# A two-layer transformer block on one core: conditioning pieces one block later, a third piece in four blocks, and reduction rounds spread over four blocks

**Profile.** How to read it: one execution, slowest core, us unless ns; L and a number is a source line. 1 busy time by engine, 2 the same in 40 slices (tenths; PEclk the granted TensorE clock), 3 DMA queues, 4 the chain that set the end, 5 groups by cost and what they waited for, 6 DMA issues and landing times.

```text
span 1188.4 us, 13540 instructions
## 1 busy us (share of the span) xinstructions
PE 1109.0 (93%) x5156; PEld 833.6 (70%) x5162; DVE 829.2 (70%) x1532; ACT 462.5 (39%) x797; POOL 12.0 (1%) x30
## 2 busy tenths in 40 slices
PE   5999999989979899999989999999888898999998
PEld 1678887755456578887767888776545666888877
DVE  1787786687688866676386777757768787756544
ACT  2543333212257553344244433422114664534431
POOL 4000000000000000000000000000000000000000
PEclk9999999999989999999989999999999799999999
DMA  9799986574522179787428998963564120976732
GB/s 357 270 389 369 331 305 235 194 199 119 178 71 72 36 267 327 274 279 248 148 68 315 371 353 309 322 225 124 135 213 142 34 72 10 317 232 205 235 118 71
DMA packets 153460, 253.70 MB, mean 213 GB/s; under 512 B 9638, under 2 KB 128052, under 8 KB 145204
## 3 DMA queue, kind: packets, MB, share of 16 engines
q1 hardware_dynamic: 152692, 251.53, 61.7%
q10 hardware_dynamic: 704, 1.30, 0.3%
HBM read 251.76 MB, written 1.05 MB: 213 GB/s over the span
## 4 chain that ended last, share of the span: by engine, by line
PE 74%; DVE 15%; DMA 6%; ACT 2%; issue 2%; SPq 1%; DVEq 0%; ACTq 0%
PE ps L604 11%; PE ps L602 11%; PE ps L603 11%; PE ps L709 7%; PE ps L623 6%; PE ps L627 6%; PE ps L625 6%; DMA ada<-in_ada_w_dram 6%; PE ps L585 4%; PE ps L614 2%; PE ps L730 2%; DVE wlo L1369 2%; DVE h L1392 1%; DVE tlo L1398 1%; DVE sq L1391 1%
## 5 line engine op out<-in xcount | busy, mean ns | idle before, releaser
L602 PE MATMUL ps<-wh,uh 128*128 128x512 f32 x640 | 252.6, 395 | 0.0
L604 PE MATMUL ps<-wlo,uh 128*128 128x512 f32 x640 | 249.5, 390 | 0.0
L603 PE MATMUL ps<-wh,ul 128*128 128x512 f32 x640 | 249.2, 389 | 0.0
L1369 DVE TENSOR_TENSOR wlo<-wide,wh 128x1024 fp32r<-128x1024 f32 x176 | 207.6, 1220 | 11.6 <-ACT wh L1012 10.4
L1012 ACT CAST wh<-wide 128x1024 fp32r<-128x1024 f32 x176 | 175.9, 1050 | 2.3 <-DMA wide<-in_ffn_w_in_dram 2.3
L1463 DVE TENSOR_TENSOR fa<-fs,ps 128x512 f32<-128x512 f32 x44 | 30.3, 688 | 203.5 <-ACT fs L1043 203.2
L1043 ACT ACTIVATE fs<-ps 128x512 f32<-128x512 f32 x44 | 26.3, 597 | 344.7 <-PE ps L604 330.0
L623 PE MATMUL ps<-th,fh 128*128 128x512 f32 x352 | 140.6, 400 | 0.0
L604 PEld LDWEIGHTS ps<-wlo,uh 128*128 128x128 f32 x640 | 120.1, 188 | 25.6
L627 PE MATMUL ps<-tlo,fh 128*128 128x512 f32 x352 | 138.0, 392 | 0.0
L625 PE MATMUL ps<-th,fl 128*128 128x512 f32 x352 | 137.6, 391 | 0.0
(11 more groups left out here) (286 smaller groups left out, 1218.8 us busy)
## 6 DMA issues: line engine op xcount, KB each, us to landing
wide<-in_ffn_w_in_dram SPq DMA_DIRECT2D x176, 512.0 KB, 5.3
ada<-in_ada_w_dram SPq DMA_DIRECT2D x60, 1024.0 KB, 7.8
tall<-in_ffn_w_out_dram SPq DMA_DIRECT2D x44, 1024.0 KB, 6.4
wide<-in_w_in_dram SPq DMA_DIRECT2D x14, 1024.0 KB, 7.9
tall<-in_w_out_dram SPq DMA_DIRECT2D x8, 1024.0 KB, 8.0
ada<-in_ada_w_dram SPq DMA_DIRECT2D x16, 512.0 KB, 6.0
wide<-in_c_cmp_w_dram SPq DMA_DIRECT2D x4, 1024.0 KB, 10.3
wide<-in_w_in_dram SPq DMA_DIRECT2D x4, 832.0 KB, 8.1
```

The costliest lines, as they stand in the source:

```text
L602: mm(o, uh[:, k, rows_], wh[:, hsl, :, k, :], start=(k == 0), stop=False, skip_group_check=True)
L603: mm(o, ul[:, k, rows_], wh[:, hsl, :, k, :], start=False, stop=False, skip_group_check=True)
L604: i = mm(o, uh[:, k, rows_], wlo[:, s, :, k, :], start=False, stop=(k == KD - 1), skip_group_check=True)
L1369: tt(wlo[:, n % 2, :, ks, :], raw, wh[:, (n + 1) % 2, :, ks, :].bitcast(F32), ALU.subtract)\
```

**Timings so far.**

| what | value |
|---|---|
| time before, median of 3 runs | 1192.97 us (1188.93 to 1194.72) |
| profiled execution: its own time, its span | 1190.18 us, 1188.4 us |
| TensorE (PE) busy | 1109.0 us, 93% of the span |
| VectorE (DVE) busy | 829.2 us, 70% |
| ScalarE (ACT) busy | 462.5 us, 39% |
| one low half of wide / tall on VectorE (L1369 / L1398) | 1220 ns / 1219 ns, 176 / 104 of them |
| one conditioning piece on VectorE (L1380, 128x2048) | median 2345 ns |
| one gated product on VectorE (L1463) | 688 ns |
| one `ada` load, issue to landing | median 7.8 us (1 MB), 6.0 us (0.5 MB) |
| DMA over the span; highest of 40 slices | 213 GB/s; 389 GB/s |
| chain that ended last | PE 74%, DVE 15%, DMA 6%, ACT 2%, issue 2%, SP queue 1% |

**Computes.**

```python
D_MODEL, SEQ, DEPTH, D_FF = 1024, 256, 2, 2816

def swiglu(u, w_in, w_out):
    gate, up = jnp.split(u @ w_in, 2, axis=-1)
    return (jax.nn.silu(gate) * up) @ w_out

cond = jax.nn.silu(c)
for l in range(DEPTH):
    mod = (cond @ ada_w[l] + ada_b[l]).reshape(bsz, 9, 1, dm)     # ada_w[l]: 1024 x 9216
    sh1, sc1, g1, sh2, sc2, g2, sh3, sc3, g3 = [mod[:, i] for i in range(9)]
    u = rms_norm(h, norm_g[l, 0]) * (1.0 + sc1) + sh1
    h = h + 0.5 * g1 * swiglu(u, ffn_w_in[l, 0], ffn_w_out[l, 0])
    u = rms_norm(h, norm_g[l, 1]) * (1.0 + sc2) + sh2
    h = h + g2 * hybrid_mixer(u, ...)
    u = rms_norm(h, norm_g[l, 2]) * (1.0 + sc3) + sh3
    h = h + 0.5 * g3 * swiglu(u, ffn_w_in[l, 1], ffn_w_out[l, 1])
```

**Change tried.** The pieces of a feed-forward come one block later on VectorE: the first is taken at the end of block 1 instead of block 0. Blocks 3 to 6 have three pieces instead of two, so that 22 of the 24 pieces of a first feed-forward are taken inside it, where 20 were, and two instead of four remain for the mixer. In the order of the loads a block's pieces stand partly after its first wide half and partly behind its tall load, where they stood after each wide half. The rounds stand one after block 7, two each in blocks 8 and 9, and one in block 10 on TensorE, where they stood two each in blocks 8, 9 and 10; on VectorE the first of a block's rounds stands ahead of the low halves of the tall rows, and round 5 stays at the end. Between the two layers, the first two wide roundings and low halves of the next layer move ahead of the last block's activation split.

```diff
--- before.py
+++ after.py
@@ -91,9 +91,12 @@
 ADAW = 2 * DM
 ADA_F0, ADA_F1 = 3 * KD, 2 * KD
 ADA_L = ADA_F0 + ADA_F1
-F0_PIECES = [(0, 1), (2, 3), (4, 5), (6, 7), (8, 9), (10, 11), (12, 13), (14, 15), (16, 17), (18, 19), (20, 21)]
+ADA_MID = {2: (1,), 3: (3,), 4: (6,), 5: (9,), 6: (12,), 7: (15,), 8: (17,), 9: (19,), 10: (21,)}
+ADA_END = {1: (0,), 2: (2,), 3: (4, 5), 4: (7, 8), 5: (10, 11), 6: (13, 14), 7: (16,), 8: (18,), 9: (20,)}
+ADA_IN_HALF = {2: (3,), 3: (5,), 4: (8,), 5: (11,), 6: (14,), 7: (17,), 8: (19,), 9: (21,)}
+ADA_IN_END = {0: (0, 1), 1: (2,), 2: (4,), 3: (6, 7), 4: (9, 10), 5: (12, 13), 6: (15, 16), 7: (18,), 8: (20,)}
 ROUNDS = (6, 6)
-ROUND_AT = {NPAIR - 3: (0, 1), NPAIR - 2: (2, 3), NPAIR - 1: (4, 5)}
+ROUND_AT = {NPAIR - 4: (None, 0), NPAIR - 3: (1, 2), NPAIR - 2: (3, 4), NPAIR - 1: (5, None)}
 NB = NPAIR
 ROW_HI = {0: 2, 1: 3, 2: 4, 3: 5, 4: 6, 5: 7, 6: 9, 7: 10}
 ROW_LO = {0: 3, 1: 4, 2: 5, 3: 6, 4: 7, 5: 8, 6: 10, 7: 11}
@@ -415,6 +418,13 @@
                 k, e = (n // 2, n % 2) if n < 2 * KD else (n - 2 * KD, 2)
                 fill_ada(ada_at(l, 0, n), ADAW, ada_w[l, k * P:(k + 1) * P, ADAW * (e + 1):ADAW * (e + 2)])
 
+            def ada_piece(l, f, n):
+
+                if f == 0:
+                    ada_f0(l, n)
+                elif n < 2 * KD:
+                    ada_f1(l, n // 2, n % 2)
+
             def ada_f1(l, k, e):
 
                 rows_ = slice(k * P, (k + 1) * P)
@@ -437,13 +447,13 @@
                     for c in range(2):
                         if b + 2 < NB:
                             ffn_wide(l, f, b + 2, c)
-                        if f == 0:
-                            for n in F0_PIECES[b][c:c + 1]:
-                                ada_f0(l, n)
-                        elif b < KD:
-                            ada_f1(l, b, c)
+                        if c == 0:
+                            for n in ADA_IN_HALF.get(b, ()):
+                                ada_piece(l, f, n)
                     if b + 1 < NB:
                         ffn_tall(l, f, b + 1)
+                    for n in ADA_IN_END.get(b, ()):
+                        ada_piece(l, f, n)
                     if b == 2 and f == 0:
                         if l:
                             sp.wait_ge(h_ready, norm_at(l - 1, 2, 3))
@@ -671,15 +681,15 @@
                 gate_up_first(l, f)
                 for b in range(1, NB):
                     gate_up(l, f, b)
-                    todo = [r for r in ROUND_AT.get(b, ()) if r < rounds]
+                    early, late = [r if r is not None and r < rounds else None for r in ROUND_AT.get(b, (None, None))]
                     down(l, f, b - 1, ((0, 0), (0, 1)))
-                    if todo:
-                        mod_round(l, f, todo[0])
+                    if early is not None:
+                        mod_round(l, f, early)
                     if b in (1, NB - 1):
                         turn_f(l, f, b)
                     down(l, f, b - 1, ((1, 0), (1, 1)))
-                    if todo:
-                        mod_round(l, f, todo[1])
+                    if late is not None:
+                        mod_round(l, f, late)
                     if 1 < b < NB - 1:
                         turn_f(l, f, b)
                 down(l, f, NB - 1)
@@ -1046,9 +1056,12 @@
                             round_wide(l, f, b + 1, c)
                     for a in range(2):
                         round_tall(l, 2 * f, 2 * b + a)
+                    if b == NB - 1 and f == 1 and not last:
+                        for c in range(2):
+                            round_wide(l + 1, 0, 0, c)
                 round_f(l, f, NB - 1)
                 if f == 1 and not last:
-                    for c in range(4):
+                    for c in range(2, 4):
                         round_wide(l + 1, 0, 0, c)
 
             def copy_proj(l, chunk):
@@ -1438,7 +1451,7 @@
             def ffn(l, f, last=False):
                 j = 2 * f
                 rounds = 2 if last else ROUNDS[f]
-                pieces = F0_PIECES if f == 0 else [(2 * b, 2 * b + 1) for b in range(KD)] + [()] * 3
+                pieces = 3 * KD if f == 0 else 2 * KD
                 if l or f:
                     scale_rows(l, j)
                 modulate(l, j, uf, range(4))
@@ -1455,8 +1468,8 @@
                     if b + 1 < NB:
                         for c in range(2):
                             rest_wide(l, f, b + 1, c)
-                    if b:
-                        for n in pieces[b - 1][1:]:
+                    for n in ADA_MID.get(b, ()):
+                        if n < pieces:
                             ada_step(l, f, n)
                     dve.wait_ge(silu_ready, ff_at(l, f, b, 1, 2))
                     g = gu_bank(b, 0)
@@ -1464,20 +1477,22 @@
                     if b + 1 < NB:
                         for c in range(2, 4):
                             rest_wide(l, f, b + 1, c)
+                    early, late = [r if r is not None and r < rounds else None for r in ROUND_AT.get(b, (None, None))]
+                    if early is not None and early < 5:
+                        mod_round(l, f, early)
                     for a in range(2):
                         rest_tall(l, j, 2 * b + a)
-                    for r in ROUND_AT.get(b, ()):
-                        if r < min(rounds, 5):
-                            mod_round(l, f, r)
-                    if b < NB - 1:
-                        for n in pieces[b][0:1]:
+                    if late is not None:
+                        mod_round(l, f, late)
+                    for n in ADA_END.get(b, ()):
+                        if n < pieces:
                             ada_step(l, f, n)
+                    if b == NB - 1 and f == 1 and not last:
+                        for c in range(2):
+                            rest_wide(l + 1, 0, 0, c)
                 rest_f(l, f, NB - 1)
                 if rounds == 6:
                     mod_round(l, f, 5)
-                if f == 1 and not last:
-                    for c in range(2):
-                        rest_wide(l + 1, 0, 0, c)
                 if f == 0:
 
                     V.tensor_copy(latg[:, 0:2], vt[:, 0, bass.ds(l * 2 + 56, 2)])
@@ -1506,7 +1521,7 @@
                 for hf in range(2):
                     dve.wait_ge(mod_ps, rounds_at(l, 0, ROUNDS[0] + hf))
                     gate_part(1, hf, 2 + hf).then_inc(mod_red, 1)
-                for n in range(F0_PIECES[NB - 1][0], 3 * KD):
+                for n in range(3 * KD - 2, 3 * KD):
                     ada_step(l, 0, n)
                 dve.wait_ge(s_small, (l + 1) * 160)
 
```

**Estimate beforehand.** TensorE, busy for 93% of the span, was taken as the bound, with its idle time to win: 6.2 + 4 + 3.5 + 1 = 14.7 us, less 3 us for late pieces, giving 1181 us, between 1173 and 1190.

**Outcome.** Run time went down by 1.6%.

The changed kernel takes 1171.01 us (median of 4 executions, 1165.02 to 1175.27); the kernel before took 1190.95 us beside it (1188.31 to 1194.72). The ratio is 0.984, 95% interval 0.980 to 0.987: faster by 16 to 23 us. The profiled execution of the changed kernel took 1165.02 us, its fastest, at a granted clock of 0.987; the one before had 1190.18 us at 0.978.

What follows compares the result with a forecast made beforehand.

Steps and rivals of the forecast that it cites:

- The stall of block 1: Start of three feed-forwards: transposes of block 0's activations wait behind the first conditioning piece; all 6.2 us should go.
- The rounds' waits of 5.6 us: Six reduction rounds: spread singly, odd ones ahead of the low halves, they should lose some 4 of 5.6 us.
- Taking 3 us back from the sum: Blocks 3 to 6 of a first feed-forward: VectorE and loads nearly full, so 3 us deducted for late pieces.
- The forecast's rival: Two buffers can't turn three pieces a block; eight blocks lose about 2 us each, near 1195 us; slower 0.06.
- 15.7 of a block's 17 us: Blocks 3 to 6 of a first feed-forward: VectorE's subtractions, three pieces and small products fill about 15.7 us.
- The mixers: Two pieces instead of four ahead of the lat norm in each mixer: 3.5 us gained over two layers.
- The seam between the layers: Between the layers: moving two low halves of the next layer ahead of the residual gains perhaps 1 us.

**Why the prediction was wrong.**

The main cause of the gain is three waits of TensorE on VectorE that the change takes away: in block 1 of three feed-forwards for a gated product that stood behind the second conditioning piece (6.2 us), at the rounds for VectorE's sums (5.6 us), and in the mixers for the norm of the first projection (the lat norm), which stood behind four pieces on VectorE (3.5 us, of which 1.6 remain, for a copy of ScalarE). With the first two pieces, the rounds and the mixer's four pieces put back together the kernel took 1189.35 us, against 1190.7 for the kernel before and 1171.0 for the changed one: 18 of the 20 us. What these waits don't cover is in part the granted clock (last item). The direction and the places were forecast; the size was not: about 12 us were expected, and 19.9 came.

- **The stall of block 1, forecast at 6.2 us, was right in size and wrong in its cause.** The prediction held that at the start of three feed-forwards the product of block 0 stood behind the first piece; it was the product of block 1 and the second piece. With the first piece alone put back the kernel took 1169.0 us and had no such wait; with the second put back as well 1175.7 us, and 6.7 us of wait. VectorE's order was: low half of a tall row, piece 1, the low half of block 0's activations, two low halves of a wide row, piece 2, product of block 1. The piece directly ahead of the product, whose load landed at 62.5 us, was the one to name. In block 1 only half a down product (12 matmuls) stands ahead of the transposes that need the product, so a late product is felt soon. The Trainium skill's page "PSUM — Partial Sum Buffer", section "Engine vs sequencer instructions", says that VectorE's queue is strictly first in, first out. The trace agrees: the product's input was written by ScalarE before, and it started 0.1 us after the piece's end, at 63.90 us.
- **The rounds' waits of 5.6 us were to lose only some 4 us; that was too small.** All of it went: no wait of a round is left, and over blocks 3 to 10 the lead (how much earlier a block's gated product starts than in the kernel before) grows by 6.0 us in the four feed-forwards together. With the rounds put back it grows by 0.0, and the same 3.1 and 2.5 us of wait return. In the first of the changed kernel's double-round blocks VectorE has the first sum done by 181.4 us, ahead of the tall low halves, and TensorE asks for the bank at 183.0 us; a discount on a wait that the profile before names needs a new wait that can be named as well, and there was none.
- **Taking 3 us back from the sum for pieces that land late was the step that failed most plainly.** The pieces do land late. Between the products of blocks 3 and 4 of the first feed-forward VectorE stood idle 2.31 and 2.60 us for two of them, and 3.6 of the 3.8 us of lead that the product of block 3 had were gone at that of block 4:

```profile
102.81 2.35 DVE L1393 SCALAR_TENSOR_TENSOR acc<-ada,cond,acc 128x2048 f32<-128x2048 f32 x1 [2.31 <-DMA ada<-in_ada_w_dram]
...
110.75 2.35 DVE L1393 SCALAR_TENSOR_TENSOR acc<-ada,cond,acc 128x2048 f32<-128x2048 f32 x1 [2.60 <-DMA ada<-in_ada_w_dram]
113.20 0.69 DVE L1476 TENSOR_TENSOR fa<-fs,ps 128x512 f32<-128x512 f32 x1
```

```profile
114.03 0.60 PE L624 MATMUL ps<-cst,fa 128*128 128x128 f32 x4
```

  But in blocks 2 to 9 the whole down product (24 matmuls, 5.4 us) stands between a block's gate and up products and its transposes, and the product at 113.20 us was done at 113.89, just ahead of them. Over the blocks with three pieces (start:end and length in us, busy us of PE, PEld, DVE, ACT, POOL, granted clock, DMA share, GB/s) TensorE has no gap at all:

```profile
60.00:165.00 105.00, 105.00 (x475) 86.72 (x474) 86.20 (x67) 44.42 (x51) 0.00 (x0) 1.00 1.03 372
```

  So the right price was 0 us in the changed kernel. The forecast's rival, VectorE falling behind in eight blocks with TensorE waiting for it, did not happen, but the margin is thin: this block came within 0.2 us of a wait, with four pieces left to each mixer one product in such a block came 0.3 us late for TensorE, and with the first two pieces put back two came 0.25 and 0.6 us late. The slack to compare a delay with is the time until the consumer's turn on TensorE, not VectorE's load, which the forecast put at 15.7 of a block's 17 us. The Trainium skill's page "DMA: Bandwidth & Descriptors", section "Bandwidth", gives 425 GB/s for a load of 16 MB on a single core. The 372 GB/s over these 105 us lie below that; whether more was to be had is not shown, as the row has the DMA engines' share at 1.03.
- **The mixers, where two pieces ahead of the lat norm instead of four were to give 3.5 us, were oversized.** TensorE's wait at the lat norm went from 3.5 to 1.6 us in two mixers, since a copy of ScalarE ends it now; over the whole first mixer the lead grew by 1.0 us. With four pieces put back the median rose by only 1.3 us, which the spread doesn't resolve.
- **The seam between the layers, where moving two low halves was to give 1 us, gave 3.3 us of lead in the profiled pair,** 2.1 of them by the clock: from the second layer's first transposes to the end of its block 0 products TensorE took 15.3 us before and 13.2 after. TensorE's idle time ahead of the second layer's first transposes fell from 3.65 to 1.86 us, and behind it the kernel before ran at 0.88 of the clock over 28 us, the changed one at full clock:

```profile
600.00:628.00 28.00, 24.27 (x106) 18.95 (x106) 22.43 (x50) 9.12 (x21) 0.00 (x0) 0.88 0.10 36
```

```profile
590.00:615.00 25.00, 22.93 (x110) 17.22 (x109) 20.56 (x47) 9.24 (x20) 0.00 (x0) 1.00 0.11 41
```

  The move of the low halves that was credited with it isn't needed for it: with the move undone the time stayed at 1171.0 us and the wait was 2.14 us, and with the rounds put back and the move kept the wait was 1.86 us. Either part takes most of it away.
- **The clock was not in the sum.** Over 55 executions of the eight kernels, span times (1 - granted clock) gives the time lost to the lower clock: 27.0 us on average before (21 executions), 22.5 us after (4). Within each kernel an execution with 1 us more of it is 0.59 us longer. By that, an estimate, 2.6 us of the mean difference of 20.3 us are clock (4.5 us if each lost us counted whole) and 17.6 us are not; and at equal clock the parts put back cost 6.7 us (two pieces), 6.2 us (rounds) and 2.3 us (mixer), together 15.2, and 17.4 us when put back at once. TensorE's idle time in the profiled executions was 79.3 us before, 79.7 us with the three parts put back and 66.3 us in the changed kernel, or 64.6 us without the 1.7 us by which one wait in its first mixer was longer than in every other run. So some 15 of the 20 us are waits, about 3 to 5 clock, and up to 2 us have no place. The 1.4 us ahead of the first block and part of the mixers' lead in the profiled pair belong to that execution alone. The clock and the waits are linked in one more place than the seam: behind the stall of block 1 the clock fell to half in some feed-forwards (before, in one of three), and there the lead grew by 4.1 us instead of 2.4 us for much the same wait (2.3 and 2.2 us). Whether the change makes low-clock time rarer elsewhere stays open: with the rounds put back, which restores their waits, the loss was lower still, 19.7 us.

**What to carry to other kernels.**

In this kernel a wait of the bounding engine that the waits list names was worth its whole time unless the change set a new wait in its place, which could be named; before taking something back for "lands late", compare the delay with the time until the consumer's turn, here 5.4 us of down matmuls. Which item in an in-order queue is to blame is read from the timeline directly ahead of the held-up instruction: here the item one place further up, when put back alone, cost nothing. When several parts are undone one by one and the mean clock varies by about a per cent between executions (0.975 to 0.987 in the changed kernel), add one run with all of them undone, and read the parts from waits and leads rather than from medians.

**What the runs showed of the hardware.**

TensorE's granted clock fell to half (of its two levels, 1.2 and 2.4 GHz, the lower) in short stretches, and in the places counted here TensorE had stood idle just before. There are 40 idle spells ahead of the first transposes of a feed-forward or a mixer in the eight profiled executions. Of the 17 that lasted 3.65 to 3.88 us, all ahead of a feed-forward, 13 were followed by such a stretch, which began within the spell or up to 1.1 us behind it; of the 22 of 1.78 to 1.87 us, 16 of them ahead of a mixer, none was; the one of 2.14 us was. Of the seven stalls of block 1 that lasted 2.16 to 2.42 us, four were followed by one, and in blocks 1 to 10 of the feed-forwards the clock fell nowhere else. The Trainium skill's page "TensorE: Matmul & The Clock Gate", Part 1, says that the lower of the two clocks is the default and that recent activity lifts it; these counts agree. It also calls the number of slow matmuls at a kernel's start variable from run to run. In this case the mean granted clock varied: in the changed kernel 0.975 to 0.987 went with spans of 1173.5 to 1163.2 us.
